# A conformer convolution block on eight cores: B and gate chunks of the input projection in full precision, A chunks split with accumulating transfers, other slot counts and tap shares

## The chip, the cores and the metric

The kernel runs on all 8 cores of one Trainium2 chip. Each core holds 256 of the 2048 tokens and computes everything for them; no core talks to another. The metric is the device time of the slowest core in microseconds (us). Cores 0 to 3 are one die, cores 4 to 7 the other.

## The reference

DEPTH is 1, so only the first mixer, a conformer convolution module, runs. D is 1024, E is 2048, all data is float32:

```
hn = rmsnorm(x, norm_g)
a, b, gate = split(hn @ w_in, 3)              # each [2048, 2048]
v = a * sigmoid(b)
v = causal_dwconv(v, w_dw) + b_dw             # width 31, per channel
v = layernorm(v, ln_g, ln_b)
out = rmsnorm(x + (silu(v) * silu(gate)) @ w_out, final_g)
```

## The kernel before

**Tiling.** Channels lie on the 128 partitions and tokens along the free dimension. A core works on 288 columns (256 tokens and 32 before them); A and B parts need 286 of them, gates 256. The input projection is 48 chunks, each one 128-channel block of A, B or gate: 8 stationary pieces of 128x128 against the normalised input. A chunk's weights are one 512 KB transfer on SP's queue into one of RAW slots of `w_raw`. The fixed list `ORDER` sets the chunk order for every engine: chunk 0 is gate 0, then for each pair p of blocks B, A, B, A, then one gate (none after pair 0); nine gates stand at the end, of which the last LATE = 3 chunks (45 to 47) run after the layer norm's last sums. So A2 is chunk 6, gate 1 chunk 9, A15 chunk 38 and gate 7 chunk 39.

**Two ways to multiply a chunk** (`project`). A chunk marked in `FULL` is multiplied straight from `w_raw` in float32; TensorE then shows two instructions for each of the 8 pieces, 16 in all (line 816). Any other chunk is split: ScalarE rounds the weights into `w_hi` (`make_hi`, line 416), `w_lo` becomes the rest, and TensorE runs three fp32r matmuls for each piece, 24 in all (line 824). `w_lo` is made in one of two ways: VectorE subtracts (`make_lo`, line 549), or ScalarE writes minus `w_hi` into the slot (line 419) and GpSimd issues a transfer that adds the raw weights from memory to it (`add_lo`, line 742). hi and lo of chunk i + LOOK are made in step i. There are SPLIT slots for `w_hi` and for `w_lo`. All 16 chunks of the output projection are split, with `w_lo` by VectorE.

**Convolution.** The 31 taps of a block are shared out: ScalarE multiplies ACT_TAPS of them (`products`, lines 460 and 463), two taps to a 512-column tile; GpSimd adds these tiles up (`add_products`, line 754) and folds the halves (line 758); VectorE does the other DVE_TAPS as multiply-adds (lines 593 to 599) into a PSUM accumulator and adds GpSimd's sum (MERGE, line 570). Blocks go in 8 pairs. Four PROD slots lie between ScalarE and GpSimd.

**Order inside a step.** Every engine runs its own program in order. The planner `paced` hands out products and taps per step, from a budget in us (ACT_STEP, DVE_STEP) less that step's other work:

```
ACT_UNTIL = paced(2 * ACT_TAPS * PAIRS, ACT_STEP, lambda n: AT[PART_A, 2 * (n // (2 * ACT_TAPS)) + 1] + 2,
                  lambda i: 0.95 * (not FULL[i + LOOK]) * (1 if lo_on_dve(i + LOOK) else 2) + 0.28 * (ORDER[i][0] != PART_A), 0.41)
DVE_UNTIL = paced(len(CONV), DVE_STEP, dve_ready,
                  lambda i: 1.14 * split_next(i) + 0.37 * (ORDER[i][0] == PART_A), 0.40)
```

In a step ScalarE first drains chunk i - 1 (sigmoid for B, copy or silu for a gate), then makes hi of chunk i + LOOK, then does its products. VectorE first multiplies A by the sigmoid (`glu`, line 558), then makes lo, then does its taps. GpSimd issues the accumulating transfer, then adds. TensorE needs a PSUM bank drained four chunks back. Before step 0, hi and lo of the first LOOK chunks are made ahead of h (line 632), the normalised input.

**Layer norm and output.** When a pair is convolved (lines 842 and 846, `add_sums`), TensorE sums its blocks and their squares over channels in float32: 8 instructions for a pair. `SUM_STEP` follows from VectorE's plan. After the last pair's sums (these wait for the last MERGE), VectorE, ScalarE and GpSimd work out 1/sigma while TensorE runs chunks 45 to 47; then come normalising, gating, a split of y, and the output projection (line 873, 192 matmuls of 512 columns), residual and final norm. SP's queue loads output weights ahead through the same raw slots.

Of the kernel before, what the change touches and what calls it, by code (L numbers as in the profile page):

```python
# [23 lines left out]
BLOCKS = E // P  # L24
# [12 lines left out]

PART_A, PART_B, PART_G = 0, 1, 2
GATES_AFTER_PAIR = (0, 1, 1, 1, 1, 1, 1, 1)
FULL_CHUNKS = (0, 1)  # L40
FULL_GATES = tuple(range(6, 16))
ACT_TAPS = 12
DVE_TAPS = TAPS - ACT_TAPS
ADDS = ACT_TAPS // 2
ACT_STEP, DVE_STEP = 3.4, 3.4
LOOK = 4
RAW, SPLIT, PROD, PACC, SQ, UBANKS = 6, 7, 4, 6, 4, 4
LO_BY_DMA = tuple(range(6, 3 * BLOCKS, 2))
LATE = 3
RSTD_AT = 1, 1  # L50
OUT_FIRST = 3
# [9 lines left out]
def chunk_order():  # L61

    order, gates = [(PART_G, 0)], iter(range(1, BLOCKS))
    for p in range(PAIRS):
        for blk in (2 * p, 2 * p + 1):
            order += [(PART_B, blk), (PART_A, blk)]
        order += [(PART_G, next(gates)) for _ in range(GATES_AFTER_PAIR[p])]
    return order + [(PART_G, blk) for blk in gates]


ORDER = chunk_order()
N_IN = len(ORDER)
N_ALL = N_IN + BLOCKS
AT = {chunk: i for i, chunk in enumerate(ORDER)}

FULL = [i < N_IN and (i in FULL_CHUNKS or ORDER[i][0] == PART_G and ORDER[i][1] in FULL_GATES) for i in range(N_ALL)]

RAW_GATES = 1 + sum(GATES_AFTER_PAIR[:PAIRS - 1])

# [1 line left out]
def nth_split(i):  # L81

    return i - sum(FULL[:i])


SPLIT_CHUNKS = [i for i in range(N_ALL) if not FULL[i]]

def lo_on_dve(i):
    return i not in LO_BY_DMA


def nth_lo(i):

    return sum(lo_on_dve(j) == lo_on_dve(i) for j in SPLIT_CHUNKS if j < i)


def lo_slot_use(i):

    n = nth_split(i)
    return sum(not lo_on_dve(j) and (nth_split(j) - n) % SPLIT == 0 for j in SPLIT_CHUNKS if j < i) + 1  # L100
# [32 lines left out]
def paced(count, budget, ready, fixed, cost):  # L133


    done, until, left = 0, [], 0.0
    for step in range(N_IN):
        left = min(left, 0.0) + budget - fixed(step)
        while done < count and left > 0 and ready(done) <= step:
            done, left = done + 1, left - cost  # L140
        until.append(done)
    return until


def split_next(step):
    return not FULL[step + LOOK] and lo_on_dve(step + LOOK)


ACT_UNTIL = paced(2 * ACT_TAPS * PAIRS, ACT_STEP, lambda n: AT[PART_A, 2 * (n // (2 * ACT_TAPS)) + 1] + 2,
                  lambda i: 0.95 * (not FULL[i + LOOK]) * (1 if lo_on_dve(i + LOOK) else 2) + 0.28 * (ORDER[i][0] != PART_A), 0.41)  # L150


def adds_ready(products):

    done = 0
    while done < 2 * ADDS * PAIRS:
        p, j, side = done // (2 * ADDS), done % (2 * ADDS) // 2 + 1, done % 2
        if 2 * ACT_TAPS * p + 4 * min(j, ADDS - 1) + 2 * side + 2 > products:
            break
# [4 lines left out]
def dve_ready(n):  # L164

    what, p, _, _ = CONV[n]
    if what == MERGE:
        return next((i + 2 for i in range(N_IN) if ACT_UNTIL[i] >= 2 * ACT_TAPS * (p + 1)), N_IN)
    return AT[PART_A, 2 * p + 1] + 1
# [6 lines left out]
def step_of(n):  # L176

    return next((i for i in range(N_IN) if DVE_UNTIL[i] > n), N_IN)
# [10 lines left out]
SUM_STEP = [step + 1 for step in SQUARE_STEP]  # L189
assert all(FULL[N_IN - LATE:N_IN]) and all(N_IN + k in SPLIT_CHUNKS for k in range(BLOCKS))  # L190
assert SHIFT_STEP + 2 <= step_of(CONV_AT[TAP, CENTER_PAIRS, 0, 0]) < N_IN


def conv_block_kernel(nc, xT, x_rows, ident_in, vec_in, w_dw, final_g, w_in, w_out, out):
# [4 lines left out]
    with ctx:  # L199
# [63 lines left out]
        def part(t, n, size):  # L263
            return t[:, n * size:(n + 1) * size]
# [68 lines left out]
        def wait_used(eng, i):  # L333

            eng.wait_ge(mm_done, i + 1)
# [32 lines left out]
        def wait_raw_free(eng, i):  # L368

            if FULL[i]:  # L370
                wait_used(eng, i)
# [38 lines left out]
        def _(act):  # L410
            def make_hi(i):
                if FULL[i]:
                    return
                wait_loaded(act, i)
                free_split_slot(act, i)
                nc.scalar.activation(part(w_hi, nth_split(i) % SPLIT, D), part(w_raw, i % RAW, D), ACT.Copy)\  # L416
                  .then_inc(hi_set, 1)
                if not lo_on_dve(i):
                    nc.scalar.activation(part(w_lo, nth_split(i) % SPLIT, D), part(w_raw, i % RAW, D), ACT.Copy,  # L419
                                         scale=-1.0).then_inc(neg_set, 1)  # L420

            def drain(i):

                kind, blk = ORDER[i]
                if kind == PART_A:
                    return
                act.wait_ge(mm_done, i + 1)
                if kind == PART_B:
                    if blk >= 2:
                        act.wait_ge(v_ready, blk - 1)  # L430
                    nc.scalar.activation(part(sig, blk % 2, T)[:, FIRST:T], u[i % UBANKS][:, FIRST:T], ACT.Sigmoid)\
                      .then_inc(sig_ready, 1)
                else:

                    nc.scalar.activation(part(gate, blk, TOK), u[i % UBANKS][:, 0:TOK],  # L435
                                         ACT.Copy if blk < RAW_GATES else ACT.Silu).then_inc(gate_ready, 1)

            def products(lo, hi):

                for r in range(lo, hi):  # L440
                    p, n = r // (2 * ACT_TAPS), r % (2 * ACT_TAPS)
                    j, s, side = n // 4, n % 4 // 2, n % 2
# [29 lines left out]
            for n in range(X_PIECES):  # L472
                act.wait_ge(x_in[n], 16)
                nc.scalar.activation(part(x_sq, n, KX * T), part(x_sb, n, KX * T), ACT.Square).then_inc(x_squared, 1)
            for i in range(LOOK):
                make_hi(i)
# [4 lines left out]
            for i in range(N_IN - LATE):  # L481
                if i:
                    drain(i - 1)
                if i + LOOK <= N_IN:
                    make_hi(i + LOOK)
                products(ACT_UNTIL[i - 1] if i else 0, ACT_UNTIL[i])
# [56 lines left out]
        def _(dve):  # L543
            def make_lo(i):
                if FULL[i] or not lo_on_dve(i):
                    return
                dve.wait_ge(hi_set, nth_split(i) + 1)
                slot = nth_split(i) % SPLIT
                nc.vector.tensor_tensor(part(w_lo, slot, D), part(w_raw, i % RAW, D),  # L549
                                        part(w_hi, slot, D).bitcast(f32), ALU.subtract).then_inc(lo_set, 1)  # L550
# [70 lines left out]
            for n in range(X_COLS):  # L621
                nc.vector.tensor_scalar(diag[0:XC, n * XC:(n + 1) * XC], ident[0:XC, 0:XC], x_r[:, n:n + 1], None,
                                        op0=ALU.mult).then_inc(x_diag, 1)
            for i in range(LOOK):
                make_lo(i)
# [313 lines left out]
```

## Time and profile before

| what | value |
|---|---|
| median of 3 runs | 282.02 us (281.99 to 282.29) |
| the profiled execution: its own time | 283.27 us |
| its span on the slowest core (core 0) | 281.5 us |
| spans of cores 0 to 7 | 281.5, 278.0, 270.1, 272.8, 278.4, 278.7, 277.0, 278.5 us |
| busy share of the span on core 0 | TensorE 85%, VectorE 81%, ScalarE 67%, GpSimd 49% |
| granted TensorE clock, mean, cores 0 to 7 | 0.895, 0.908, 0.878, 0.863, 0.906, 0.906, 0.912, 0.906 |

The span runs from a core's first to its last instruction. Busy time counts work and not waiting on semaphores, but an instruction that is held up by another engine's use of a port counts as busy. The durations of TensorE's matmuls overlap, so its pace is read from start to start. The granted clock is given as a share of full speed.

### The profile page before, as it was taken

To read this page: it belongs to the slowest core of one execution; us is meant where nothing else is said; L and a number is where in the kernel's file an instruction comes from. 1 tells how busy PE (TensorE), PEld (TensorE's weight loads), DVE (VectorE), ACT (ScalarE), POOL (GpSimd) and SP (SyncE) were. 2 spreads that over 40 slices of the span, in tenths; PEclk is the share of its full clock that TensorE was granted. 3 is DMA by queue.
4 is the path that set the end of the run, shared out by engine and by line. 5 is a ranking of instruction groups with operands and counts; after the bars stand their busy time and mean duration, and the time that the engine had idled before them with its cause. 6 is when DMAs were issued, how large, how long until landed. Compare 5 with 4: busy or idle time off the path is not lost.

```text
span 281.5 us, 3981 instructions; the slowest of 8 cores (270.1 to 281.5 us)
## 1 busy us (share of the span) xinstructions
PE 239.8 (85%) x1336; PEld 216.8 (77%) x1336; DVE 228.2 (81%) x449; ACT 188.0 (67%) x349; POOL 137.5 (49%) x128
## 2 busy tenths in 40 slices
PE   0379949999989699999998989995169899999991
PEld 0367949999989599989998978883058788888880
DVE  0459374899999999999999999999977399984043
ACT  3137874799999969899999969841036468662121
POOL 2400213398998987977999999980001000000000
PEclk9999986999999799999999999886658888888887
DMA  6972999659978989688407912422002299900011
GB/s 150 291 244 64 281 285 295 194 134 240 278 169 232 249 241 232 158 223 190 110 2 181 343 55 88 123 110 75 0 3 75 75 316 331 365 35 0 0 75 75
DMA packets 13556, 46.34 MB, mean 165 GB/s; under 512 B 1632, under 2 KB 1888, under 8 KB 13536
## 3 DMA queue, kind: packets, MB, share of 16 engines
q1 hardware_dynamic: 11232, 37.71, 40.5%
q0 software_dynamic: 2304, 8.39, 16.6%
q8 instruction: 10, 0.16, 0.2%
q14 instruction: 10, 0.08, 0.1%
HBM read 45.04 MB, written 1.05 MB: 164 GB/s over the span
## 4 chain that ended last, share of the span: by engine, by line
DVE 53%; PE 25%; DMA 8%; issue 6%; ACT 5%; SPq 2%; DVEq 0%; POOLq 0%; POOL 0%; ACTq 0%
DVE acc L599 35%; PE u L873 16%; DVE w_lo L549 10%; PE u L816 5%; DMA w_raw<-w_in_dram 4%; DMA w_lo<-w_in_dram 4%; PE u L824 3%; ACT w_hi L416 2%; DVE conv L570 2%; DVE v L558 2%; DVE acc L596 1%; DVE h L632 1%; PE bc_ps L842 1%; ACT w_lo L419 1%; DVE conv L576 1%
## 5 line engine op out<-in xcount | busy, mean ns | idle before, releaser
L599 DVE SCALAR_TENSOR_TENSOR acc<-v,wdw,acc 128x256 f32<-128x256 f32 x288 | 115.6, 476 | 0.0
L754 POOL TENSOR_TENSOR pacc<-pacc,prod 128x512 f32<-128x512 f32 x80 | 108.3, 1429 | 10.1 <-ACT prod L463 9.8
L824 PE MATMUL u<-h_hi,w_hi 128*128 128x286 f32 (+1 forms) x288 | 87.1, 303 | 5.4 <-DMA w_lo<-w_in_dram 5.4
L824 PE MATMUL u<-h_lo,w_hi 128*128 128x286 f32 (+1 forms) x288 | 85.4, 297 | 0.0
L824 PE MATMUL u<-h_hi,w_lo 128*128 128x286 f32 (+1 forms) x288 | 85.2, 296 | 0.0
L463 ACT ACTIVATE prod<-v,wdw 128x256 f32<-128x256 f32 x160 | 69.3, 509 | 4.9 <-POOL pacc L754 4.6
L549 DVE TENSOR_TENSOR w_lo<-w_raw,w_hi 128x1024 fp32r<-128x1024 f32 x36 | 59.1, 1653 | 14.9 <-ACT w_hi L416 14.9
L416 ACT ACTIVATE w_hi<-w_raw 128x1024 fp32r<-128x1024 f32 x52 | 54.5, 1056 | 10.1 <-DMA w_raw<-w_in_dram 8.5
L824 PEld LDWEIGHTS u<-h_hi,w_hi 128*128 128x128 f32 x288 | 55.5, 193 | 6.3 <-issue 6.0
L824 PEld LDWEIGHTS u<-h_lo,w_hi 128*128 128x128 f32 x288 | 55.5, 193 | 0.2
L824 PEld LDWEIGHTS u<-h_hi,w_lo 128*128 128x128 f32 x288 | 55.4, 192 | 0.0
L816 PE MATMUL u<-h,w_raw 128*128 128x256 f32 (+1 forms) x176 | 44.9, 417 | 2.0 <-DVE h L632 1.9
L816 PEld LDWEIGHTS u<-h,w_raw 128*128 128x128 f32 x176 | 36.5, 210 | 9.2 <-issue 2.3
L770 POOL TENSOR_TENSOR stat<-stat 128x1 f32<-128x1 f32 x2 | 1.1, 547 | 63.9 <-DVE stat L715 63.9
L742 POOL DMA_DIRECT2D w_lo<-w_in_dram x16 | 14.4, 901 | 34.5 <-ACT w_lo L419 34.2
L873 PE MATMUL u<-w_hi,y_hi 128*128 128x512 f32 x64 | 27.8, 434 | 0.8 <-ACT gate L435 0.8
L873 PE MATMUL u<-w_lo,y_hi 128*128 128x512 f32 x64 | 27.7, 433 | 0.0
L873 PE MATMUL u<-w_hi,y_lo 128*128 128x512 f32 x64 | 27.7, 433 | 0.0
L842 PE MATMUL bc_ps<-conv,ones_e 128*128 128x256 f32 x32 | 10.6, 463 | 12.1 <-DVE conv L570 11.9
L842 PEld LDWEIGHTS bc_ps<-conv,ones_e 128*128 128x128 f32 x32 | 6.8, 227 | 14.2 <-DVE conv L570 12.9
L873 PEld LDWEIGHTS u<-w_hi,y_hi 128*128 128x128 f32 x64 | 13.9, 218 | 4.0 <-ACT gate L435 1.2
L419 ACT ACTIVATE w_lo<-w_raw 128x1024 fp32r<-128x1024 f32 x16 | 17.0, 1061 | 0.0
(68 smaller groups left out, 212.8 us busy)
## 6 DMA issues: line engine op xcount, KB each, us to landing
w_raw<-w_in_dram SPq DMA_DIRECT2D x48, 512.0 KB, 7.2
w_lo<-w_in_dram POOLq DMA_DIRECT2D x16, 512.0 KB, 7.4
w_raw<-w_out_dram SPq DMA_DIRECT2D x16, 512.0 KB, 6.7
x_sb<-xT_dram SPq DMA_DIRECT2D x4, 288.0 KB, 5.2
rows<-x_rows_dram SPq DMA_DIRECT2D x2, 512.0 KB, 8.8
out_dram<-rows SPq DMA_DIRECT2D x4, 256.0 KB, 2.0
fin_g<-final_g_dram SPq DMA_DIRECT2D x1, 512.0 KB, 7.5
wdw<-w_dw_dram SPq DMA_DIRECT2D x1, 248.0 KB, 9.5
```

Source lines behind the costliest of these rows:

```text
L416: nc.scalar.activation(part(w_hi, nth_split(i) % SPLIT, D), part(w_raw, i % RAW, D), ACT.Copy)\
L419: nc.scalar.activation(part(w_lo, nth_split(i) % SPLIT, D), part(w_raw, i % RAW, D), ACT.Copy, scale=-1.0).then_inc(neg_set, 1)
L463: nc.scalar.activation(dst, tap(c, k), ACT.Copy, scale=weight(c, k)).then_inc(prod_ready, 1)
L549: nc.vector.tensor_tensor(part(w_lo, slot, D), part(w_raw, i % RAW, D), part(w_hi, slot, D).bitcast(f32), ALU.subtract).then_inc(lo_set, 1)
L558: nc.vector.tensor_tensor(part(v, blk, T)[:, FIRST:T], u[i % UBANKS][:, FIRST:T], part(sig, blk % 2, T)[:, FIRST:T], ALU.mult).then_inc(v_ ...
L599: nc.vector.scalar_tensor_tensor(out=a, in0=tap(c, k), scalar=weight(c, k), in1=a, op0=ALU.mult, op1=ALU.add)\
L742: pool.dma_start(part(w_lo, slot, D), source(i), accum_op=ALU.add).then_inc(lo_added[slot], 16)
L754: nc.gpsimd.tensor_tensor(total, total, part(prod, fill % PROD, 2 * TOK), ALU.add)\
L816: last = nc.tensor.matmul(to, w_raw[:, at:at + P], hk(h if i else xg, k, lo), start=k == 0, stop=k == KD - 1)
L824: last = nc.tensor.matmul(to, stationary(w, i, k), hk(hp, k, lo), start=k == 0 and n == 0, stop=k == KD - 1 and n == 2)
L842: nc.tensor.matmul(mean_bc, ones_e[:, :], part(conv, 2 * p + side, TOK), start=p == 0 and side == 0, stop=p == PAIRS - 1 and side == 1, sk ...
L873: last = nc.tensor.matmul(u[2 * t + b][:, :], y_parts[y][:, t * P:(t + 1) * P], w[:, at:at + BANK], start=k == 0 and n == 0, stop=last_k a ...
```

## The change

Seven constants and two rules change; no function has a new line.

- `FULL` is now every chunk of the input projection that is not A: all 16 B chunks and all 16 gates, where it was chunks 0 and 1 and gates 6 to 15. So 20 chunks (B1 to B15 and gates 1 to 5) go from split to full precision; 16 A chunks stay split.
- `lo_on_dve`: `w_lo` of A0 and A1 is made by VectorE, that of A2 to A15 by ScalarE and an accumulating transfer (14 of these, where there were 16). VectorE makes 2 in the projection, where it made 20. The 16 output chunks stay with VectorE.
- RAW 6 to 10 slots, SPLIT 7 to 5 (the same memory in all), LOOK 4 to 6.
- ACT_TAPS 12 to 14, so VectorE has 17 taps of 31 (it had 19) and GpSimd adds 7 tiles for a block (6).
- Both planner budgets 3.4 to 3.7 us.

```diff
-FULL_CHUNKS = (0, 1)
-FULL_GATES = tuple(range(6, 16))
-ACT_TAPS = 12
+ACT_TAPS = 14
-ACT_STEP, DVE_STEP = 3.4, 3.4
-LOOK = 4
-RAW, SPLIT, PROD, PACC, SQ, UBANKS = 6, 7, 4, 6, 4, 4
-LO_BY_DMA = tuple(range(6, 3 * BLOCKS, 2))
+ACT_STEP, DVE_STEP = 3.7, 3.7
+LOOK = 6
+RAW, SPLIT, PROD, PACC, SQ, UBANKS = 10, 5, 4, 6, 4, 4
+LO_BY_DMA_FROM = 2
-FULL = [i < N_IN and (i in FULL_CHUNKS or ORDER[i][0] == PART_G and ORDER[i][1] in FULL_GATES) for i in range(N_ALL)]
+FULL = [i < N_IN and ORDER[i][0] != PART_A for i in range(N_ALL)]
 def lo_on_dve(i):
-    return i not in LO_BY_DMA
+    return i >= N_IN or ORDER[i][1] < LO_BY_DMA_FROM
```

Evaluating the planner's lines with these values puts the pairs' sums behind chunks 23, 24, 25, 28, 33, 38 and 42 and the last behind chunk 44 (before: 27, 28, 29, 33, 39, 43, and two behind 44), and the first sum of all (line 832) behind chunk 17 (before 20).

## Rows read from the trace of the kernel before

**Rows 1.** Cores: span and mean granted clock.
```profile
core 0: 281.5 us, clock 0.895
...
core 2: 270.1 us, clock 0.878
```

**Rows 2.** The page's chain that ended last, by engine, and one piece of it.
```profile
DVE 53%; PE 25%; DMA 8%; issue 6%; ACT 5%; SPq 2%; DVEq 0%; POOLq 0%; POOL 0%; ACTq 0%
...
31.02 10.73 DMA w_lo<-w_in_dram
```

**Rows 3.** TensorE of core 0: start, length, instructions, idle before.
```profile
25.10 0.50 PE L824 MATMUL u<-h_hi,w_hi 128*128 128x286 f32 x1
...
41.88 0.58 PE L824 MATMUL u<-h_hi,w_hi 128*128 128x286 f32 x1 [3.82 <-DMA w_lo<-w_in_dram]
...
206.37 2.08 PE L842 MATMUL bc_ps<-conv,ones_e 128*128 128x256 f32 x4 [8.41 <-DVE conv L570]
...
224.53 0.52 PE L873 MATMUL u<-w_hi,y_hi 128*128 128x512 f32 x1 [0.78 <-ACT gate L435]
```

**Rows 4.** Core 0 by stretch: length, TensorE busy, granted clock, DMA share.
```profile
99.00:144.00 45.00, 44.75 (x330) 1.00 0.70 179
...
177.00:194.00 17.00, 13.87 (x53) 0.81 0.39 124
```

**Rows 5.** Core 2 by stretch: length, the five engines' busy time, clock, DMA.
```profile
44.00:54.00 10.00, 10.00 (x80) 10.00 (x79) 8.33 (x17) 7.15 (x15) 6.95 (x6) 1.00 1.03 297
...
100.00:144.00 44.00, 44.00 (x288) 43.04 (x287) 43.33 (x89) 38.23 (x76) 36.39 (x31) 0.81 0.61 156
...
214.50:219.00 4.50, 4.50 (x22) 3.80 (x21) 3.02 (x7) 1.67 (x4) 0.00 (x0) 1.00 0.35 117
```

**Rows 6.** TensorE's pace on core 0, whole chunks from start to start.
```profile
169.22:176.13 6.91, 6.91 (x34) 1.00 0.29 84
...
59.95:66.24 6.29, 6.29 (x50) 1.00 0.51 96
69.39:72.23 2.84, 2.84 (x26) 1.00 0.89 159
```

**Rows 7.** The same on core 2; its last matmuls and the output's first.
```profile
57.08:67.64 10.56, 10.56 (x75) 0.81 0.68 166
171.93:188.74 16.81, 16.81 (x66) 0.81 0.36 118
...
207.01 4.90 PE L816 MATMUL u<-h,w_raw 128*128 128x256 f32 x18
211.74 0.71 PE L794 MATMUL col_ps<-diag,ones 128*128 128x128 f32 x4
...
220.00 0.47 PE L873 MATMUL u<-w_hi,y_hi 128*128 128x512 f32 x1 [0.78 <-ACT gate L435]
```

**Rows 8.** Groups of instructions of core 0: busy, mean ns.
```profile
L754 POOL TENSOR_TENSOR pacc<-pacc,prod 128x512 f32<-128x512 f32 x80 | 108.3, 1429 | 10.1 <-ACT prod L463 9.8
L742 POOL DMA_DIRECT2D w_lo<-w_in_dram x16 | 14.4, 901 | 34.5 <-ACT w_lo L419 34.2 <-POOL pacc L754 0.2
L758 POOL TENSOR_TENSOR pacc<-pacc 128x256 f32<-128x256 f32 x16 | 12.8, 850 | 0.0
...
L549 DVE TENSOR_TENSOR w_lo<-w_raw,w_hi 128x1024 fp32r<-128x1024 f32 x36 | 59.1, 1653 | 14.9 <-ACT w_hi L416 14.9
```

**Rows 9.** VectorE and GpSimd of core 0 in order of time.
```profile
55.86 5.98 DVE L549 TENSOR_TENSOR w_lo<-w_raw,w_hi 128x1024 fp32r<-128x1024 f32 x1 [1.03 <-ACT w_hi L416]
61.76 4.39 DVE L599 SCALAR_TENSOR_TENSOR acc<-v,wdw,acc 128x256 f32<-128x256 f32 x11
...
161.71 12.41 POOL L754 TENSOR_TENSOR pacc<-pacc,prod 128x512 f32<-128x512 f32 x10
```

**Rows 10.** ScalarE of core 0: two early hi copies, five products.
```profile
17.71 1.06 ACT L416 ACTIVATE w_hi<-w_raw 128x1024 fp32r<-128x1024 f32 x1 [0.60 <-DMA w_raw<-w_in_dram]
...
43.02 2.10 ACT L463 ACTIVATE prod<-v,wdw 128x256 f32<-128x256 f32 x5
```

## The prediction

> **What bounds the kernel now.** I read the cores first, then the chain that ended last, then TensorE in order of time, then the granted clock by stretch on two cores. The cores stand apart: core 0 takes 281.5 us and core 2 takes 270.1 us at a lower mean clock [rows 1]. The chain on core 0 gives VectorE 53% and TensorE 25% [rows 2]: VectorE's taps set the end of the convolution, and from then on TensorE does. TensorE waited 8.41 us for the last pair; its last sums start at 206.37, the output projection at 224.53, and the span ends 56.9 us after that [rows 3]. But TensorE has little slack ahead of it: between 99 and 144 us it is busy for 44.75 of 45 us [rows 4]. So two engines are full together, and an edit that relieves VectorE and loads TensorE only changes which of them is last.
>
> The clock makes the cores differ. Core 0 runs at full clock until the gates of the end, at 0.81 from 177 [rows 4]. Core 2 runs at 1.00 until 54, then at 0.81, and is back at 1.00 from 214.5 [rows 5]. At 0.81 it is busy 44.00 of 44 us: there TensorE itself is the bound of the projection. Core 2 was nevertheless quicker, since VectorE needed that time anyway and its output ran at full clock.
>
> **Prices of a chunk.** At full clock: two full gates in 6.91 us, so 3.46 each; two split chunks of 286 columns in 6.29, so 3.15; a split gate 2.84 [rows 6]. At 0.81: three split chunks in 10.56, so 3.52; four full gates in 16.81, so 4.20 [rows 7]. A full chunk of 286 columns has no row after B0, which waited for its input. Full-precision time should follow the columns: 286/256 gives 3.86 and 4.69 us. The bounds are the gate's 3.46 and 4.20 from below and, from above, the price plus the 0.2 us by which neighbours' starts scatter. Nearest is the gate with the same instructions, so I take 3.86 and 4.69. Eight float32 instructions of a pair's sums are half a gate: 1.73 or 2.10.
>
> **The change part by part.**
>
> *TensorE.* Each B chunk costs 0.71 us more at full clock and 1.17 more at 0.81, each gate 0.62 or about 1.0. Over 13 B chunks and 5 gates from chunk 6 on that is 12.3 us or 20.2 us.
>
> *VectorE.* 32 taps go, at 4.39 us for 11, 0.40 each [rows 9]: 12.8 us. 18 of the 36 lo subtractions go. These take 1.2 us when alone, but 1.65 on average [rows 8], and one took 5.98 us over a burst of GpSimd adds [rows 9]. At the mean this is 29.7 us. Together VectorE loses 42 us of the 165 before its last MERGE; a pair now costs it 34 x 0.40 + 2 x 0.36 + 2 x 0.33, about 15 us, plus about a microsecond of waits. The Trainium skill (SBUF — State Buffer, the passage on the shared port pair) says that a VectorE instruction with two SBUF inputs contends with a GpSimd instruction that reads SBUF, and one with at most one SBUF input does not. The 5.98 us row agrees with it, and by it the taps, whose accumulator is in PSUM, lose nothing to more GpSimd adds.
>
> *ScalarE.* 20 hi copies and 2 negations less, 32 products more at 0.42 us (2.10 for five [rows 10]). A pair needs 28 x 0.42, four copies of 0.95 and 1.7 of drains and square: 17.3 us.
>
> *GpSimd.* 16 adds more. Without VectorE's subtractions between them ten took 12.41 us [rows 9], 1.24 each; the mean is 1.43 [rows 8]. A pair is 12 adds, 2 folds and 1.75 DMA issues, 17.9 us at the low price and 20.4 at the mean.
>
> *What covers these.* TensorE's pair is 2 x 3.15 + 2 x 3.86 + 3.46 + 1.73 = 19.2 us at full clock and 2 x 3.52 + 2 x 4.69 + 4.20 + 2.10 = 22.7 at 0.81. It is longer than all three others, so the edits on them cost nothing, and the relief gives nothing beyond TensorE's own end. At full clock the cover over GpSimd is gone if adds stay at 1.43.
>
> *Slots and look-ahead.* With ten slots A2's weights are there when ScalarE reaches them after h, and the accumulating transfer can start about 4 us sooner; the 3.82 us stall at chunk 6 goes [rows 3], and with it the chunk behind that ran at half clock (1.2 GHz). Later the six steps of look-ahead are over 19 us against the 10.73 of the transfer that chunk 6 waited for [rows 2]. If that cover is gone, each miss costs up to the 3.8 of chunk 6. In SP's order a load waits for a chunk ten back, so it lands before ScalarE wants it. In the output projection five slots let ScalarE copy chunk k only when k - 5 is used. I followed the chain hi, lo, gating, split of y through: it keeps ahead by more than 1 us until the last chunks, where up to 0.3 us shows at full clock. I add 0.3; lower bound 0, upper bound one copy, 1.05.
>
> *The start.* VectorE now makes lo of A1 (chunk 4) before h, where it made lo of chunk 3. The hi copy of chunk 3 started at 17.71, waiting for its transfer [rows 10]; the next transfer is about 1.3 us later (bounds 1.0 and 1.7, as loads are spaced). So B0 ends 1.3 us later: chunk 2 starts at 25.1 + 1.3 = 26.4, and with 3.36 + 3.86 + 3.15 + 3.86 chunk 6 starts at 40.6, where it started at 41.9.
>
> **The sum.** What decides is when a core's clock falls. Core 2's fell at 54 and stayed down for 160 us, while it multiplied split chunks. Core 0's was still 1.00 over two float32 gates up to 176 [rows 6] and down from 177 [rows 4], after some 10 us of float32 back to back; five more cores fell within 4 us of it in the same gates. With the change float32 chunks begin at once and make up over half of the projection. So I take it that at least one pair of cores falls at 50 to 110 us, as cores 2 and 3 do now; that is a choice, not a measured fact. With core 2's times: chunks 6 to 9 at full clock 3.15 + 3.86 + 3.15 + 3.46 = 13.6, to 54.2. Chunks 10 to 38 at 0.81: 12 x 3.52 + 12 x 4.69 + 5 x 4.20 + six sums and the shift sum, 7 x 2.10, = 134.3, to 188.5. Chunks 39 to 44 and one sum: 6 x 4.20 + 2.1 = 27.3, to 215.8. The taps, products and adds of pair 7 (13.6, 11.8 and 16 us from A15's end at 188.5) are done by then, so no 8.4 us wait. The last sums with the square that ScalarE can only do behind its last drain: 2.1, to 217.9. From the end of the sums to the output: 4.6 us of statistics (207.1 to 211.74 [rows 7]), 0.45, 3.0 and 3.46 of gates at full clock, 0.9 of draining: 12.4, to 230.3. Core 2 ends 270.07 - 220.00 = 50.1 us after its first output matmul [rows 1, 7]; with 0.3 this is 280.7. Against the span of 281.5 that is 0.8 less; the profiled execution's own time was 283.27 and the runs' median 282.02, so I take 0.8 off the median: 281.2, and write **281.0**. A fall at 100 us instead gives the same within 0.5, since the low clock of the output then costs what the projection saves.
>
> **The rivals.**
>
> *The clock falls late everywhere (268 to 279).* Speaking for it: six cores stayed at 1.00 for 130 us of dense work. Then chunks 6 to 38 take 127.2 us plus about 1, to 168.8; 39 to 44, partly at 0.81, 25.8; last sums and their square 2.5; 13.4 to the output; then core 0's 56.9: 267.4, a median of 268. A fall between 110 and 170 lies between.
>
> *GpSimd becomes the bound (287), slower.* It starts adding at about 42.5. If adds keep 1.43 us, folds 0.85, issues 0.90 and it waits 10.1 us for products as now [rows 8], it ends at 42.5 + 137.3 + 13.6 + 12.6 + 10.1 = 216.1. It decides from where its pair exceeds TensorE's 22.7 us (19.2 at full clock), that is from an end later than 215.8. With core 0's late clock the 75.1 us from the last sums to the end then give 291, with core 2's 283. Against it: 1.24 us where VectorE makes no lo.
>
> *The low clock holds to the end (289).* Then the sum stands until 217.9, 13.3 follow and then core 0's 56.9, with 0.3 to 1 on top: 289. Against it: core 2 came back to 1.00 with its matmuls going on [rows 5]. The Trainium skill (TensorE: Matmul & The Clock Gate, the note on the peak-current limiter in Part 1) says that a die falls to 13/16 within some 5 to 20 us of its third core's dense matmuls and stays there while the load lasts. The trace agrees with the level, 0.81, but not with the rest: die 1 kept 1.00 for 130 us.
>
> **How the numbers follow.** The forecast 0.57, its own range 279 to 283 (the start 0.3 to 0.4 either way, the slots up to 0.75 more, B chunks 12 x 0.2 = 2.4 more at most; priced like gates they would be 5.9 less, which I count for a third); late clock 0.24; GpSimd 0.12; low to the end 0.07. The range 269 to 286 leaves out the last, half of GpSimd's and the lowest of the late case, together under 0.2. No change is 0.2% here, 0.56 us, about what the runs scatter. Below 281.46: 0.6 of the forecast case and all of the late one, 0.58. Within: a quarter of the forecast case, 0.15. Above: the rest, 0.27.
>
> **What would show it.** TensorE without a wait for VectorE's MERGE before the last sums, and dense from 40 us; B chunks at 3.86 or 4.69; GpSimd's adds near 1.25; no VectorE subtraction over 1.3 us; some pair of cores at 0.81 from 50 to 110 us. It is wrong if all cores keep 1.00 to 170, if TensorE waits for hi, lo or drains in the projection, or if a full B chunk has another price.

## The result and the profile after

The kernel after takes 257.97 us (median of 4 runs, 257.63 to 258.26), the kernel before beside it 282.00 (280.17 to 282.29). The ratio is 0.9177 [0.9121, 0.9234]: 8.2% faster, where 281.0 with a range of 269 to 286 was predicted. Three later sets of runs, on two chips, gave the same kernel 282, where the kernel before took 275 to 276: there the change lost 2 to 3%, as the experiments show. Ratios leave out executions in which one die ran at a lower clock than the other; where all executions of a kernel did, medians are given alone.

The cores come first, as in [rows 1]: span and mean granted clock of the kernel after.

```profile
core 0: 255.1 us, clock 0.995
...
core 4: 256.4 us, clock 0.985
```

All eight cores lie between 254.5 and 256.4 us, and no mean clock is below 0.985. No core of this execution is at 0.81 at any time, where before all eight were for a part of theirs. Core 4 by stretch, first with all five engines (busy us of TensorE, its weight loads, VectorE, ScalarE and GpSimd, then granted clock, DMA share and GB/s), then TensorE alone:

```profile
20.00:27.00 7.00, 5.02 (x14) 3.78 (x15) 6.68 (x9) 3.67 (x6) 0.00 (x0) 0.76 0.88 308
40.00:100.00 60.00, 60.00 (x334) 53.06 (x333) 48.37 (x124) 55.02 (x119) 55.14 (x50) 1.00 0.83 206
100.00:166.00 66.00, 66.00 (x359) 58.29 (x357) 53.74 (x137) 56.08 (x123) 61.60 (x55) 1.00 0.70 175
```

```profile
23.40:26.60 3.20, 3.20 (x9) 0.50 0.84 321
27.00:250.00 223.00, 220.98 (x1136) 1.00 0.64 168
...
152.78:156.43 3.65, 3.65 (x18) 1.00 0.47 145
118.08:121.42 3.34, 3.34 (x27) 1.00 1.01 260
168.52:182.33 13.81, 13.81 (x65) 1.00 0.38 118
```

From 40 us to the end of the A and B chunks TensorE is busy all the time, and from 27 to 250 us it is idle for 2.0 of 223 us at full clock. GpSimd is next with 61.60 of 66 us; VectorE, which was the bound in [rows 2], has 53.74. The last three rows are the prices: a full B chunk and the split A chunk behind it start 3.65 and 3.34 us apart, 6.99 together where 3.86 + 3.15 = 7.01 was predicted (the split between the two is blurred by overlapping starts), and four full gates take 13.81, 3.45 each (predicted 3.46). The one odd stretch is 23.4 to 26.6: core 4 runs its first dense chunk at half clock. Cores 5 and 6 do so too, the other five do not.

The end, from TensorE's order of time on core 4, answers to [rows 3]:

```profile
21.98 1.20 PE L814 MATMUL u<-h,w_raw 128*128 128x286 f32 x4 [3.04 <-DVE h L630]
...
41.38 0.50 PE L822 MATMUL u<-h_hi,w_hi 128*128 128x286 f32 x1
...
191.87 1.13 PE L840 MATMUL bc_ps<-conv,ones_e 128*128 128x256 f32 x4 [0.74 <-DVE conv L568]
...
205.45 0.47 PE L871 MATMUL u<-w_hi,y_hi 128*128 128x512 f32 x1 [0.78 <-ACT gate L433]
```

The stall of 3.82 us at chunk 6 is gone, and the wait of 8.41 us at the last sums is 0.74. This splits the 25.1 us between the spans (281.5 to 256.4). The last sums start 14.5 us sooner (206.37 to 191.87): the gain of the full-precision chunks, as the next experiments show. From there to the output 13.6 us pass, not 18.2 (4.6 us), and the output takes 51.0 us, not 56.9 (5.9 us): these 10.5 us are the granted clock, 1.00 where core 0 of the kernel before had 0.50 behind its long wait and then 0.81 to the end:

```profile
201.00:211.00 10.00, 4.63 (x11) 0.50 0.01 2
212.00:224.00 12.00, 11.75 (x47) 0.81 0.27 87
224.00:269.00 45.00, 44.47 (x170) 0.81 0.47 164
```

The half clock went with the wait that the change removes. That no core stood at 0.81 is not assured by the change, as its repeats show.

The page's chain by engine, against [rows 2]; then groups of the slowest core, against [rows 8]; then GpSimd in order of time, against [rows 9]:

```profile
PE 77%; issue 8%; DMA 4%; ACT 3%; SPq 2%; POOL 2%; DVE 2%; DVEq 0%; POOLq 0%; ACTq 0%
```

```profile
L752 POOL TENSOR_TENSOR pacc<-pacc,prod 128x512 f32<-128x512 f32 x96 | 124.6, 1655 | 12.7 <-ACT prod L461 12.7
...
L547 DVE TENSOR_TENSOR w_lo<-w_raw,w_hi 128x1024 fp32r<-128x1024 f32 x18 | 21.9, 1223 | 10.1 <-ACT w_hi L414 10.1
...
L568 DVE TENSOR_TENSOR conv<-acc,pacc 128x256 f32<-128x256 f32 x16 | 6.8, 425 | 26.3 <-POOL pacc L756 26.3
```

```profile
156.02 14.91 POOL L752 TENSOR_TENSOR pacc<-pacc,prod 128x512 f32<-128x512 f32 x12
```

The chain is TensorE for 77%. A subtraction of VectorE falls from 1653 to 1223 ns, and twelve adds in a row take 14.91 us, 1.24 each; the group's mean of 1655 ns counts overlapping records twice. VectorE now waits 26.3 us for GpSimd's folded sums, 8.2 of it for the last pair: GpSimd has come within a microsecond of being the bound. That answers to the page of the Trainium skill that the prediction used (SBUF — State Buffer, the passage on the shared port pair): such a subtraction contends with GpSimd's reads. The trace agrees: none of the 18 runs beside an add any more, and all take 1.22 us, 0.43 less than the mean before.

### The profile page after: what moved, and what is told of

The parts are those of the page before. It is cut to its first block, busy times and chain, and to the rows that moved or that the text cites. A ratio compares the mean times of both kernels' runs of the same rounds, so it can differ in the third digit from the quotient of the medians.

```text
span 256.4 us, 3633 instructions; the slowest of 8 cores (254.5 to 256.4 us)
## 1 busy us (share of the span) xinstructions
PE 233.2 (91%) x1176; PEld 201.5 (79%) x1176; DVE 180.7 (70%) x399; ACT 180.4 (70%) x359; POOL 150.1 (59%) x142
## 3 DMA queue, kind: packets, MB, share of 16 engines
q0 software_dynamic: 2016, 7.34, 17.2%
## 4 chain that ended last, share of the span: by engine, by line
PE 77%; issue 8%; DMA 4%; ACT 3%; SPq 2%; POOL 2%; DVE 2%; DVEq 0%; POOLq 0%; ACTq 0%
PE u L814 38%; PE u L822 20%; PE u L871 13%; DMA w_raw<-w_in_dram 4%; PE bc_ps L840 2%; PE bc_ps L844 2%; POOL pacc L752 1%; SPq L382 1%; ACT w_hi L414 1%; PE bc_ps L830 1%; SPq L386 1%; POOL pacc L756 1%; ACT pacc L458 0%; ACT prod L461 0%; ACT pacc L461 0%
## 5 line engine op out<-in xcount | busy, mean ns | idle before, releaser
L752 POOL TENSOR_TENSOR pacc<-pacc,prod 128x512 f32<-128x512 f32 x96 | 124.6, 1655 | 12.7 <-ACT prod L461 12.7
L814 PE MATMUL u<-h,w_raw 128*128 128x286 f32 (+1 forms) x496 | 118.6, 396 | 3.0 <-DVE h L630 3.0
L814 PEld LDWEIGHTS u<-h,w_raw 128*128 128x128 f32 x496 | 94.4, 192 | 21.7 <-issue 3.4
L414 ACT ACTIVATE w_hi<-w_raw 128x1024 fp32r<-128x1024 f32 x32 | 33.3, 1048 | 10.9 <-DMA w_raw<-w_in_dram 7.6
L822 PE MATMUL u<-h_hi,w_hi 128*128 128x286 f32 x128 | 40.7, 318 | 0.0
L822 PE MATMUL u<-h_hi,w_lo 128*128 128x286 f32 x128 | 37.6, 294 | 0.0
L822 PE MATMUL u<-h_lo,w_hi 128*128 128x286 f32 x128 | 37.5, 293 | 0.0
L547 DVE TENSOR_TENSOR w_lo<-w_raw,w_hi 128x1024 fp32r<-128x1024 f32 x18 | 21.9, 1223 | 10.1 <-ACT w_hi L414 10.1
L871 PE MATMUL u<-w_hi,y_hi 128*128 128x512 f32 x64 | 25.1, 392 | 1.3 <-ACT gate L433 0.8
L568 DVE TENSOR_TENSOR conv<-acc,pacc 128x256 f32<-128x256 f32 x16 | 6.8, 425 | 26.3 <-POOL pacc L756 26.3
L822 PEld LDWEIGHTS u<-h_hi,w_hi 128*128 128x128 f32 x128 | 24.1, 188 | 0.8
L822 PEld LDWEIGHTS u<-h_lo,w_hi 128*128 128x128 f32 x128 | 24.0, 188 | 0.8
L822 PEld LDWEIGHTS u<-h_hi,w_lo 128*128 128x128 f32 x128 | 24.0, 188 | 0.0
L556 DVE TENSOR_TENSOR v<-u,sig 128x286 f32<-128x286 f32 x16 | 7.2, 450 | 14.5 <-PE u L822 14.5
```

Source lines behind the costliest of these rows:

```text
L556: nc.vector.tensor_tensor(part(v, blk, T)[:, FIRST:T], u[i % UBANKS][:, FIRST:T], part(sig, blk % 2, T)[:, FIRST:T], ALU.mult).then_inc(v_ ...
L568: nc.vector.tensor_tensor(part(conv, c, TOK), dve_sum(p, side), part(pacc, c % PACC, 2 * TOK)[:, 0:TOK], ALU.add).then_inc(conv_done, 1)
L752: nc.gpsimd.tensor_tensor(total, total, part(prod, fill % PROD, 2 * TOK), ALU.add)\
L814: last = nc.tensor.matmul(to, w_raw[:, at:at + P], hk(h if i else xg, k, lo), start=k == 0, stop=k == KD - 1)
L822: last = nc.tensor.matmul(to, stationary(w, i, k), hk(hp, k, lo), start=k == 0 and n == 0, stop=k == KD - 1 and n == 2)
L871: last = nc.tensor.matmul(u[2 * t + b][:, :], y_parts[y][:, t * P:(t + 1) * P], w[:, at:at + BANK], start=k == 0 and n == 0, stop=last_k a ...
```

## The experiments

At 0.81 cores go in pairs: 0 and 1, 2 and 3, 4 and 5, 6 and 7 fell and recovered together, within 0.5 us, in every trace. A pair that did not fall is called undisturbed. A pair is called fallen when the lower mean clock of its cores is under 0.93; for taps alone and split gates, whose waits bring half clock into every core's mean, under 0.90. The kernel before isn't counted, since most of its pairs spend some time at 0.81; its last column has the pairs over 0.93. A pair's span is that of its slower core. Set 1 ran on one chip, sets 2 and 3 on a second, 4 on a third, 5 on a fourth. Which chip ran the first set is not known.

| set | kernel | median us (range, runs) | pairs fallen | spans of the other pairs |
|---|---|---|---|---|
| first | after | 257.97 (257.63 to 258.26, 4) | 0 of 16 | 255 to 256 |
| 1 | before | 279.99 (273.7 to 281.3, 7) | | 269 to 275 |
| 1 | FULL alone | 269.47 (258.35 to 279.57, 4) | 3 of 16 | 254 to 258.5 |
| 1 | taps alone | 283.43 (279.94 to 286.96, 4) | 5 of 16 | 275 to 279 |
| 1 | gates 6 to 12 split | 286.16 (285.14 to 286.42, 4) | 9 of 16 | 282 to 285 |
| 1 | A in full too | 294.55 (294.21 to 294.99, 4) | 13 of 16 | 263 to 264 |
| 2 | before | 276.07 (273.93 to 280.64, 11) | | 270 to 273 |
| 2 | after again | 282.06 (281.95 to 282.19, 7) | 11 of 28 | 256 to 257 |
| 2 | two A chunks split | 295.38 (269.0 to 310.2, 4) | 8 of 16 | 266 to 267 |
| 2 | after, 12 taps | 281.46 (258.57 to 282.0, 6) | 8 of 24 | 255 to 257 |
| 2 | after, lo on VectorE | 282.45 (281.99 to 283.99, 4) | 9 of 16 | 257.6 to 258.1 |
| 3 | before | 275.37 (273.78 to 280.6, 11) | | 270 to 272 |
| 3 | long pause | 263.20 (263.01 to 263.35, 6) | 0 of 24 | 260 to 261.5 |
| 3 | no pause | 279.01 (254.35 to 280.05, 8) | 8 of 32 | 252 to 253 |
| 3 | after, third | 282.08 (282.04 to 297.73, 6) | 10 of 24 | 255 to 257 |
| 3 | FULL alone again | 258.08 (256.99 to 259.95, 6) | 0 of 24 | 252 to 258 |
| 4 | before | 275.0 (274.0 to 284.43, 11) | | 269 to 273 |
| 4 | loads held | 272.97 (261.44 to 286.27, 6) | 3 of 24 | 258 to 264 |
| 4 | old slots | 259.06 (258.03 to 259.98, 6) | 0 of 24 | 255 to 258 |
| 4 | shorter pause | 262.06 (261.42 to 262.46, 5) | 0 of 20 | 258.5 to 261 |
| 4 | after, fourth | 281.98 (258.99 to 282.26, 6) | 10 of 24 | 255 to 257 |
| 5 | before | 281.31 (278.92 to 284.83, 17) | | 270 to 272 |
| 5 | ten slots, LOOK 4 | 279.10 (259.28 to 293.57, 14) | 30 of 56 | 254 to 257.5 |
| 5 | old slots again | 278.05 (256.83 to 292.33, 10) | 9 of 40 | 254 to 257 |

**FULL alone**, the kernel before with one line changed, run in sets 1 and 3:

```diff
-FULL = [i < N_IN and (i in FULL_CHUNKS or ORDER[i][0] == PART_G and ORDER[i][1] in FULL_GATES) for i in range(N_ALL)]
+FULL = [i < N_IN and ORDER[i][0] != PART_A for i in range(N_ALL)]
```

> The kernel before with one edit: all B chunks and all gates in full precision; taps, slots, look-ahead and budgets stay. Theory S (the granted clock falls because of the split fp32r matmuls, of which 20 chunks go): all cores keep 0.98 or more, no stretch at 0.81, and the time is set by VectorE's 19 taps: 258 to 266 us. Rival O (the other engines' load, VectorE's above all, decides): VectorE and ScalarE stay as full as before, so the clock falls as before (means near 0.9 on most cores) and the time is 268 to 282 us.

Neither theory came out. Two of the four runs had no fall and took 258.35 and 260.31 us; in the other two three pairs fell, with 20 chunks fewer split, and they took 278.63 and 279.57.

> The kernel before with full precision in B and gates alone, again. TensorE has nearly the chunks of the kernel after. If the full-precision rule alone carries the gain, its undisturbed pairs take 252 to 258 us, within 1.5 us of the kernel after. The rival that the taps, slots and the lo rule give several us of their own: 260 us or more on undisturbed pairs.

The second time it was 0.9401 [0.936, 0.9443] of the kernel before, and its pairs took 252 to 258 us as expected. VectorE makes 24 lo subtractions in it, not 36. Its TensorE, core 0 of set 3, in order of time:

```profile
191.58 1.13 PE L842 MATMUL bc_ps<-conv,ones_e 128*128 128x256 f32 x4 [1.20 <-DVE conv L570]
...
205.16 0.47 PE L873 MATMUL u<-w_hi,y_hi 128*128 128x512 f32 x1 [0.78 <-ACT gate L435]
```

Both starts are within 0.3 us of those of the kernel after's core 4 (191.87 and 205.45), and within 0.8 us of those of its core 0 (190.79 and 204.37), which had no stretch at half clock. At full clock the one line carries the whole gain to within about a microsecond. Behind B0 the kernel after is 2.4 us quicker on core 0, but its B0 starts at 22.01 us and not at 20.41; slots, look-ahead, taps and the lo rule together add next to nothing.

**Taps alone**, the kernel before with

```diff
-ACT_TAPS = 12
+ACT_TAPS = 14
```

> The kernel before with 14 taps on ScalarE and 17 on VectorE, nothing else. Theory S: the same split chunks, so the clock falls as before (core means 0.86 to 0.91); VectorE saves 13 us before the last MERGE but TensorE's own chunks end at 191, so 273 to 279 us. Rival O: with VectorE relieved the clock stays up, means over 0.95, and 262 to 270 us.

Both expectations missed: the ratio is 1.0181 [1.0058, 1.0304], and pairs that never fell took 275 to 279 us against 269 to 275, some 5 us more. While VectorE must still make 20 lo in the projection, fewer taps do not help. Where the loss arises is seen in part: on core 4 the 36 subtractions averaged 1.92 us (1.65 in [rows 8]), and TensorE waited 7.34 us for a square that ScalarE made late. With FULL changed the same two taps are worth nothing:

**12 taps**, the kernel after with

```diff
-ACT_TAPS = 14
+ACT_TAPS = 12
```

> The kernel after with 12 taps on ScalarE as before, 19 on VectorE. The theory that TensorE is the longest and covers all others: VectorE gets 13 us more and had 8.2 us of waits before its last MERGE, plus others before, so it ends with TensorE: 256 to 260 us on pairs at full clock. The rival that the shift of taps carried part of the gain: 264 us or more.

Pairs that did not fall took 255 to 257 us, as expected, and those of the kernel after in the same set 256 to 257.

**lo on VectorE**, the kernel after with

```diff
-LO_BY_DMA_FROM = 2
+LO_BY_DMA_FROM = 16
```

> The kernel after with lo of all A chunks by VectorE, no accumulating transfer. Under cover of TensorE (19.2 us a pair against VectorE's 16 plus 2 subtractions of 1.65): 255 to 259 us at full clock, no slower. The rival that each subtraction is held up by bursts of GpSimd adds, up to 6 us each, and with seven adds a block worse than before: 262 us or more, and lo subtractions of 3 us on average.

It costs 1 to 1.5 us on undisturbed pairs. VectorE makes 14 lo more and stays under TensorE, as expected:

```profile
L547 DVE TENSOR_TENSOR w_lo<-w_raw,w_hi 128x1024 fp32r<-128x1024 f32 x32 | 41.4, 1298 | 17.4 <-ACT w_hi L414 17.4
```

Beside GpSimd's adds the longest subtraction took 2.33 us, and twelve adds took 15.9 to 16.9 us on this core, where the kernel after had 14.9: both engines pay. The price is not steady, as one subtraction of FULL alone took 9.03 us (core 0, set 3).

**Gates split** asks whether the late fall before [rows 4] came from float32 gates back to back. The kernel before with

```diff
-FULL_GATES = tuple(range(6, 16))
+FULL_GATES = tuple(range(13, 16))
```

> The kernel before with gates 6 to 12 split instead of full (gates 13 to 15 stay full), so that no float32 run stands where six cores' clock fell at 174 to 177 us. Theory S: the clock falls all the same, at the same time or earlier; 280 to 290 us. Rival F (the back-to-back float32 gates make it fall): most cores keep 1.00 through the output projection, which then runs 227 ns for a matmul and not 263, 6 to 7 us less, against some 5 us more for the added subtractions: 275 to 282 us with core means over 0.95.

Ratio 1.0393 [1.032, 1.0466], as the first theory has it. Seven gates less in float32, and pairs fell at 88 and 99 us, sooner than 177. A run of float32 gates is not needed for a fall.

**All and nearly all in full**, the kernel after with one rule of FULL changed (no A chunk split, or A0 and A1 alone):

```diff
-FULL = [i < N_IN and ORDER[i][0] != PART_A for i in range(N_ALL)]
+FULL = [i < N_IN for i in range(N_ALL)]
-LAST_SPLIT_IN = max(i for i in SPLIT_CHUNKS if i < N_IN)
+LAST_SPLIT_IN = 0
```

```diff
-FULL = [i < N_IN and ORDER[i][0] != PART_A for i in range(N_ALL)]
+FULL = [i < N_IN and (ORDER[i][0] != PART_A or ORDER[i][1] > 1) for i in range(N_ALL)]
```

> The kernel after with the A chunks in full precision too: no split chunk is left in the input projection. Theory S: clock 0.99 or more everywhere; TensorE has 14 times 0.71 = 10 us more from chunk 6 on, but starts sooner as nothing waits for lo, so 262 to 269 us, slower than the kernel after (258.0) and faster than before. Rival F (float32 work makes the clock fall): the clock falls to 0.81 in the projection and the time is 280 us or more.

> The kernel after with A2 to A15 in full precision too; A0 and A1 stay split, so the start is that of the kernel after (two lo pieces ahead of h, TensorE idle for 2 to 3 us before B0), and everything behind is float32. If the fall at 21 us of the all-full kernel belongs to its start without that pause, the clock stays up and the time is 262 to 266 us (14 times 0.71 = 10 us over the kernel after, less what waits vanish). If it belongs to dense float32 work, most pairs fall, at 25 to 60 us: 285 to 295 us.

Undisturbed pairs take 263 to 264 and 266 to 267 us, 7 to 11 more than the kernel after; 0.71 us more for each of 16 or 14 A chunks is 11.4 and 9.9, of which the first gets some back as nothing waits for lo. TensorE is the bound, and splitting A is right. Core 0 of the first by stretch:

```profile
18.00:21.40 3.40, 3.40 (x16) 1.00 1.02 341
22.00:182.00 160.00, 160.00 (x560) 0.81 0.38 116
183.00:290.00 107.00, 101.06 (x449) 1.00 0.40 123
```

With no split work in the projection at all, the clock falls at about 21.7 us, in the first full chunks, and comes back some 160 us later with the load unchanged. That refutes theory S, that split matmuls make it fall. With two A chunks split the four runs, of 269.0, 295.4, 295.4 and 310.2 us, do not decide between the two readings of the start.

**The kernel after again**, unchanged, in sets 2, 3 and 4.

> The kernel after, unchanged, on another chip, to count how often a pair of cores falls to 0.81 beside the kernel before. If the change itself keeps the clock up, all pairs keep 0.98 or more in every run: 256 to 259 us. If the first chip was only kind, one pair in several falls as in the kernel before and with full precision in B and gates alone, and those runs take 277 to 282 us.

> The kernel after, unchanged, as the measure for the two above on the same chip: pairs at full clock 255 to 257 us, fallen pairs 280 us with the fall at 26 to 27 us, and none of the pairs with a stretch at 0.5 among the fallen.

> The kernel after, unchanged, as the measure on the same chip for the three above: undisturbed pairs 255 to 257 us; on a chip like the second, 1 or 2 pairs in a run fall at 26 to 27 us and the run takes 282 us; on one like the first none does and it takes 258.

In 18 of 19 runs one to three pairs fell (31 of 76 pairs), and the kernel took 282 us (297.73 once); one run had none and took 259. Set against the medians of the kernel before on the same chips, 276.07, 275.37 and 275.0, that is 2.2 to 2.5% slower; for set 2 the ratio is 1.0269 [1.0208, 1.033], from the two runs in which pairs of both dies had fallen. The cores of one run of set 2:

```profile
core 0: 280.1 us, clock 0.889
...
core 4: 256.6 us, clock 0.990
core 5: 255.1 us, clock 0.995
```

TensorE of core 0 by stretch, and in order of time:

```profile
23.00:26.20 3.20, 3.10 (x13) 1.00 0.99 323
27.00:185.00 158.00, 158.00 (x735) 0.81 0.68 167
187.00:250.00 63.00, 61.45 (x291) 1.00 0.58 168
```

```profile
215.67 1.13 PE L840 MATMUL bc_ps<-conv,ones_e 128*128 128x256 f32 x4 [0.77 <-DVE conv L568]
...
229.25 0.47 PE L871 MATMUL u<-w_hi,y_hi 128*128 128x512 f32 x1 [0.78 <-ACT gate L433]
```

Core 4 of the same run:

```profile
23.00:26.20 3.20, 3.20 (x9) 0.50 0.94 300
27.00:185.00 158.00, 158.00 (x856) 1.00 0.69 186
```

The two cores run the same program. Core 4, whose first dense chunk ran at half clock, did the next 158 us at full clock; core 0, whose first chunk ran at full clock, fell. Over the seven profiled executions that start like this (after, its repeats, two A split, 12 taps, lo on VectorE) the 18 pairs with a core at half clock near 23 us never fell; of the other 10, 7 fell. In the kernel before half clock did not protect for long: core 3 had it from 40.3 to 47.1 us, and its pair fell at 54. The next two kernels make that half clock happen.

**Long and shorter pause**, the kernel after with B0 waiting for all four pieces of `h`, or for three:

```diff
-                            pe.wait_ge(h_set, k // KX + 1)
+                            pe.wait_ge(h_set, X_PIECES)
```

```diff
-                            pe.wait_ge(h_set, k // KX + 1)
+                            pe.wait_ge(h_set, max(3, k // KX + 1))
```

> The kernel after with one wait changed: B0 starts only when all four pieces of h are there, so TensorE idles from 19 to 25 us instead of 19 to 22. Theory P (a pair falls to 0.81 at 26 us only where neither core went through half clock just before; an idle stretch puts them there): every core shows a stretch at 0.5, no pair falls, every run takes 258 to 262 us, 2 to 3 over an undisturbed run of the kernel after. Rival (the fall is a matter of the chip and of chance, whatever the start): pairs fall as often as in the kernel after on this chip, and those runs take 281 to 285 us.

> The kernel after with B0 waiting for three of the four pieces of h: TensorE idles 5 us instead of 3. Theory P: every core shows a stretch at 0.5 and no pair falls, 259 to 262 us, less than the 263.2 of the longer pause. If some cores pass without the stretch, their pairs may fall: runs at 283 us.

Ratios 0.9582 [0.9558, 0.9605] and 0.9535 [0.9513, 0.9557]; none of 44 pairs fell, on the chips where the kernel after lost 31 of 76. The long pause took 263.0 to 263.4 us, a microsecond more than expected. Core 0 with the long pause, by stretch (the third row with all five engines) and in order of time:

```profile
20.00:23.00 3.00, 0.00 (x0) 1.00 1.06 343
23.20:29.90 6.70, 4.10 (x9) 0.50 0.50 180
26.00:30.00 4.00, 4.00 (x9) 2.88 (x10) 1.51 (x3) 3.82 (x5) 1.06 (x1) 0.50 0.17 71
30.00:250.00 220.00, 217.98 (x1123) 1.00 0.68 168
```

```profile
25.80 6.15 PE L814 MATMUL u<-h,w_raw 128*128 128x286 f32 x16 [6.81 <-DVE h L630]
```

TensorE idles 6.81 us ahead of B0 (3.04 in the kernel after), every core has a stretch at half clock and then 1.00 to the end of its dense work. Its pairs take 260 to 261.5 us, so the pause costs some 4 to 5 us, where a fall costs 24. What it does is not separated, though: B0 also comes after the burst of early loads, as TensorE's first dense 4 us now meet 71 GB/s (112 on core 0 of the kernel after, behind a first 3 us with 328). The loads alone can't be the whole of it, since core 4 of the run above met 300 GB/s at half clock and did not fall.

**No pause** fills the gap ahead of B0: hi and lo of A1 are made behind `h`, so B0 starts at 20 us. On ScalarE, and in the same way on VectorE:

```diff
-            for i in range(LOOK):
+            for i in range(4):
                 make_hi(i)
...
+            for i in range(4, LOOK):
+                make_hi(i)
```

> The kernel after with hi and lo of A1 made behind h instead of ahead of it, so that B0 starts at about 20 us with hardly any idle time of TensorE. Theory P: no core shows a stretch at 0.5, so pairs fall at least as often as in the kernel after, between 20 and 27 us; fallen runs 279 to 282 us, others 1.3 us under the kernel after, 256 to 257. Rival (the pause has nothing to do with it): as many falls as the kernel after.

Undisturbed pairs take 252 to 253 us, the quickest of all kernels here, and no core shows half clock at the start. But 8 of 32 pairs fell, in 5 of 8 runs, for a median of 279.01; in the traced run a pair fell at 21.5 us and came back at 182. A fall does not need a pause, then, and it follows the start of dense work. That pairs would fall at least as often as in the kernel after (10 of 24 in the same set) did not come out.

**Slots and early loads.** FULL alone on the old slots had not fallen in set 3. In set 1 it had, in 3 of 16 pairs. Three kernels look for the difference: the kernel after with chunks 6 to 9 loaded only when chunks 0 to 3 are multiplied; with the old slots and look-ahead; and with ten slots but the old look-ahead.

```diff
                 if i >= RAW:
                     wait_raw_free(sp, i - RAW)
+                elif i >= 6:
+                    wait_used(sp, i - 6)
```

```diff
-LOOK = 6
-RAW, SPLIT, PROD, PACC, SQ, UBANKS = 10, 5, 4, 6, 4, 4
+LOOK = 4
+RAW, SPLIT, PROD, PACC, SQ, UBANKS = 6, 7, 4, 6, 4, 4
```

```diff
-LOOK = 6
+LOOK = 4
```

> The kernel after with the loads of chunks 6 to 9 held until chunks 0 to 3 are multiplied, as six slots did; nothing else. Theory D (pairs fall at 21 to 27 us because TensorE's first dense stretch meets the transfers of the four added slots, some 330 GB/s a core): few or no pairs fall, as in the kernel with full precision alone; 257 to 260 us, the loads being in time for their chunks. Rival P (only the pause and the half-clock stretch before B0 decide): pairs fall as in the kernel after on this chip, 282 us.

> The kernel after with 6 raw and 7 split slots and a look-ahead of 4: full precision, lo rule, taps and budgets of the change, slots of before. Theory D: no or few pairs fall, and with the early start of B0 it takes 254 to 258 us, the least so far in every run. Rival (the taps or the lo rule make pairs fall): falls as in the kernel after, runs at 278 to 282 us.

> The kernel after with a look-ahead of 4; ten raw and five split slots stay. Against the kernel with old slots it differs in the slot counts alone, so that four more loads stream at some 330 GB/s while TensorE starts. Theory D: pairs fall again, at 20 to 27 us, in half of the runs or more, which then take 277 to 282 us; the others 254 to 257. Rival (the look-ahead or the start order, not the transfers, made pairs fall): none or next to none falls and all runs take 254 to 259 us.

> The kernel after with 6 raw and 7 split slots and a look-ahead of 4, again, on the same chip as the one above: no pair falls, every run takes 257 to 260 us.

Held loads: 3 of 24 pairs fell, against 10 of 24 of the kernel after beside it; A3 was then late (TensorE waited 2.56 us for its `w_lo` at 50.52), and the runs without a fall took 261.4 to 261.8 us, over the 260 expected. Old slots: none of 24, ratio 0.9427 [0.9395, 0.946], at 258.0 to 260.0 us where 254 to 258 was expected. On the fourth chip, where none was expected to fall either, the same kernel lost 9 of 40 pairs, in 6 of 10 runs, and the one with ten slots 30 of 56, in 13 of 14. The stretch from 20 to 27 us, all engines, of ten slots with LOOK 4 (core 2, which fell) and of old slots in set 4:

```profile
20.00:27.00 7.00, 7.00 (x40) 5.97 (x39) 5.26 (x8) 5.80 (x8) 0.00 (x0) 0.92 1.01 339
```

```profile
20.00:27.00 7.00, 6.90 (x39) 5.62 (x38) 5.48 (x9) 5.56 (x8) 0.00 (x0) 1.00 0.53 180
```

TensorE, ScalarE and VectorE do nearly the same; with ten slots 339 GB/s of loads run behind the first dense chunks, with the old ones 180. So the added slots, worth nothing to the undisturbed pairs (254 to 258 us either way), went with more falls on both chips. Loads are not the only cause: with old slots a pair on the fourth chip fell at 21.5 us with 142 and 198 GB/s on its two cores. Nor do the loads stand alone, since the old slots also give `w_lo` and `w_hi` seven places for five; the held loads, which change nothing else, are the cleaner test, and 3 of 24 against 10 of 24 in six runs each is thin.

## Why the prediction was wrong

**The step that failed** is "at least one pair of cores falls to 0.81 at 50 to 110 us". In the four runs of the result no pair fell; the span was 256.4 us, where this step alone gave 280.7. The prediction named it a choice and argued it from core 2 of the kernel before and from the float32 share. When pairs do fall in the new kernel, they fall at 26 to 27 us, and the share of float32 does not give the time: with less of it, in the split gates, pairs fell sooner than 177; with B and gates full on the old slots, 3 of 40 pairs fell; with A full too, 13 of 16. Worse, the case that came true was missing among the rivals: the late case let the clock fall in the gates of the end, as before, and kept core 0's output of 56.9 us. With the prediction's own terms at full clock throughout, A15 ends at 168.8; 6 x 3.46 + 1.73 gives 191.3; 2.1 + 12.4 the output at 205.8; 50.1 + 0.3 the end at 256.2. The span was 256.4. A range whose lower end came from one low-clock output had no place for it.

**TensorE's prices and order were right.** Chunk 6 starts at 41.38 (40.6 predicted; 0.8 later since core 4's first chunk ran at half clock), a B and an A chunk together and a gate are each within 0.02 us, and TensorE has no wait in the projection from 40 us on. The case that was forecast did occur on other chips: a fallen pair's last sums start at 215.67 (215.8 predicted), its output at 229.25 (230.3), its span is 280.1 (280.7). But it fell at 26.9, not from 50 on, and came back at 185.5. The totals agree because both have about 160 us at 0.81, which the prediction had taken from core 2; as to the moment of the fall the agreement is luck.

**Costs put at nothing were nearly that.** ScalarE, VectorE and the slots lie under TensorE: 12 or 14 taps gave the same within a microsecond, and lo back on VectorE cost 1 to 1.5 us. The 0.3 us for five slots stands unresolved between neighbouring cores that differ by 1 us.

**GpSimd** did not become the bound, as argued from 1.24 us an add (with which the prediction's own terms for a pair add up to 18.2 us, not 17.9), but nearly: TensorE waited 0.74 us for it through VectorE's MERGE at the last sums. It is also not what limits FULL alone, where the same wait was 1.20 with 12 taps.

**What the late rival and the low-to-the-end rival said** is answered in part: no core fell in the gates of the end in the first set, and no fall that a trace shows in the new kernels lasted to the end. But in one run each of the kernel after, of ten slots and of old slots on the fourth chip, of which no trace was kept, a pair had a mean clock of 0.82 to 0.83 and a span of 290 to 296 us. A fall of 160 us gives a mean of 0.89, so these were low for nearly the whole run, much as that rival's 289 us has it. The Trainium skill (TensorE: Matmul & The Clock Gate, the note on the peak-current limiter in Part 1) has the clock go to 13/16, and the trace agrees, at 0.81. It also has the whole die go down and stay there while the load lasts; the traces disagree, as in them single pairs fall, and return after some 160 us of unbroken work.

**Open.** What decides whether a pair falls is not settled. Shown: in the profiled runs of kernels made from the kernel after it happens at 21 to 27 us, in the first dense chunks; on one chip ten slots went with more falls than six (30 of 56 pairs against 9 of 40); behind a pause that brought half clock on every traced core none of 44 pairs fell. Not shown: whether it is the half clock, the later start or the loads already past that keeps the clock up there; why the first runs had no fall in 16 pairs with the kernel that later had 31 of 76; and whether current is the link, as the note of the Trainium skill named above has it.

## What to carry to other kernels

Price a shift between precisions on the engine that becomes the bound, chunk by chunk, and then give a time for each clock history the chip may grant, full clock to the end included. When executions of one program differ by 9% with a pair of cores at 0.81, compare undisturbed pairs for what an edit does and count fallen pairs for what it risks. Here one line gave the gain at full clock, and the extra slots added risk and no speed. With a 2 to 4 us longer idle stretch ahead of the first dense matmuls no pair fell on the two chips that it was tried on (262.06 us against 275.0, where the unchanged kernel after took 281.98). The old slots were quicker beside it (259.06, none fallen), but fell on the fourth chip, where the idle stretch was not tried.

## What the runs showed of the hardware

- The 0.81 clock takes pairs of cores (0 and 1, 2 and 3, and so on), not dies. In every trace in which a fall ends before the kernel does it lasts 159 to 162 us (26.9 to 185.5; 21.5 to 182.1; 24.0 to 183.0; 54.5 to 214.0 in the kernel before), whatever the kernel, and ends with TensorE as busy as before. By their mean clocks a few runs without a trace were low for longer.
- Four cores of a die can run dense at 1.00 for 223 us: all eight did from 27 to 250 us in the kernel after.
- A core can run its first dense 3.2 us at half clock and go straight to 1.00, while its neighbour in the pair starts at 1.00; in the kernel after and those that start like it no such pair fell (18 of 18), where 7 of 10 others did. In the kernel before a pair fell at 54 us, 7 us behind such a stretch.
- Twelve GpSimd adds of 128x512 take 1.24 us each in a row; the mean over records, 1.66, overstates them. Beside VectorE's subtractions with two SBUF inputs they took 1.3 to 1.4 (lo on VectorE).
